# Keys, C and queries turned by TensorE between z's units instead of by VectorE

**Trace summary.** How to read it: one execution, slowest core, us unless ns; L and a number is a source line. 1 busy time by engine, 2 the same in 40 slices (tenths; PEclk the granted TensorE clock), 3 DMA queues, 4 the chain that set the end, 5 groups by cost and what they waited for, 6 DMA issues and landing times.

```text
span 493.6 us, 9780 instructions; the slowest of 8 cores (484.2 to 493.6 us)
## 1 busy us (share of the span) xinstructions
PE 480.6 (97%) x4024; PEld 285.0 (58%) x4024; DVE 311.0 (63%) x696; ACT 195.9 (40%) x404; POOL 41.3 (8%) x54
## 2 busy tenths in 40 slices
PE   8799999999999999999999999999999999999994
PEld 3467753335778777777877784445555722333562
DVE  1655658999787868688786856419702503847903
ACT  4544464043555454545555533135211502232311
POOL 1011121000102011111111111000000000000000
PEclk9999998899999999999999999998999999999998
DMA  7999999994956262634444549999999999999900
GB/s 215 335 341 332 337 341 329 340 339 123 268 227 235 86 232 89 196 125 153 155 155 163 182 155 283 331 340 344 343 338 314 333 341 311 365 319 335 315 8 28
DMA packets 21740, 124.63 MB, mean 252 GB/s; under 512 B 2712, under 2 KB 5272, under 8 KB 9152
## 3 DMA queue, kind: packets, MB, share of 16 engines
q1 hardware_dynamic: 21552, 123.92, 75.3%
q10 hardware_dynamic: 144, 0.08, 0.1%
HBM read 122.28 MB, written 1.71 MB: 251 GB/s over the span
## 4 chain that ended last, share of the span: by engine, by line
PE 92%; DVE 4%; ACT 2%; DMA 1%; issue 1%; DVEq 0%; ACTq 0%
PE psum L410 40%; PE psum L399 8%; PE psum L401 8%; PE psum L400 8%; PE psum L1529 3%; PE psum L1512 2%; PE psum L1494 2%; PE psum L1362 2%; PE psum L1382 1%; PE psum L1538 1%; DMA early<-in_early 1%; PE psum L1389 1%; PE psum L1548 1%; PE psum L1556 1%; PE psum L1398 1%; PE psum L1390 1%
## 5 line engine op out<-in xcount | busy, mean ns | idle before, releaser
L399 PE MATMUL psum<-hp_hi,w_hi 128*128 128x512 f32 x168 | 67.2, 400 | 0.0
L401 PE MATMUL psum<-hp_hi,w_lo 128*128 128x512 f32 x168 | 65.7, 391 | 0.0
L400 PE MATMUL psum<-hp_lo,w_hi 128*128 128x512 f32 x168 | 65.7, 391 | 0.0
L973 DVE SCALAR_TENSOR_TENSOR cv<-raw_c,consts,cv 128x512 f32<-128x512 f32 x72 | 63.7, 885 | 2.6
L410 PE MATMUL psum<-raw_w,own 128*32 128x512 f32 x480 | 57.3, 634 | 0.0
L410 PE MATMUL psum<-raw_w,hn 128*32 128x512 f32 (+1 forms) x384 | 41.8, 589 | 0.0
L1305 DVE STREAM_TRANSPOSE g_raw<-psum 32x128 f32<-32x128 f32 (+1 forms) x72 | 21.9, 304 | 31.2 <-PE psum L410 30.2
L410 PEld LDWEIGHTS psum<-raw_w,own 128*32 128x32 f32 x480 | 15.6, 115 | 36.5 <-issue 36.3
L399 PEld LDWEIGHTS psum<-hp_hi,w_hi 128*128 128x128 f32 x168 | 31.8, 189 | 7.8 <-issue 2.0
L401 PEld LDWEIGHTS psum<-hp_hi,w_lo 128*128 128x128 f32 x168 | 31.7, 189 | 6.8
L400 PEld LDWEIGHTS psum<-hp_lo,w_hi 128*128 128x128 f32 x168 | 31.8, 189 | 5.9
(11 more groups left out here) (277 smaller groups left out, 795.4 us busy)
## 6 DMA issues: line engine op xcount, KB each, us to landing
raw_w<-in_o SPq DMA_DIRECT2D x51, 1024.0 KB, 16.0
raw_w<-in_ada SPq DMA_DIRECT2D x16, 1024.0 KB, 9.6
raw_more<-in_o SPq DMA_DIRECT2D x16, 1024.0 KB, 17.8
raw_w<-in_a SPq DMA_DIRECT2D x8, 1024.0 KB, 20.2
raw_w<-in_w SPq DMA_DIRECT2D x7, 1024.0 KB, 5.1
raw_w<-in_f SPq DMA_DIRECT2D x4, 896.0 KB, 20.0
raw_w<-in_w SPq DMA_DIRECT2D x7, 512.0 KB, 7.4
raw_more<-in_o SPq DMA_DIRECT2D x4, 768.0 KB, 11.7
```

The lines of the kernel that those rows point to most:

```text
L399: pe.matmul(bank(p), wh, hp_hi[:, k, 0:WIN], start=k == 0, stop=False)
L400: pe.matmul(bank(p), wh, hp_lo[:, k, 0:WIN], start=False, stop=False)
L401: mm = pe.matmul(bank(p), wl, hp_hi[:, k, 0:WIN], start=False, stop=k == KB - 1)
L973: ins = dve.scalar_tensor_tensor(out=out, in0=raw[:, k:k + WIN], scalar=cpar[:, t, k:k + 1], in1=out, op0=ALU.mult, op1=ALU.add)
```

**Starting point.**

- time, median of 2 runs: 497.34 us
- the profiled execution's own time: 495.43 us
- its span on the slowest core (core 5): 493.6 us
- spans of the 8 cores: 484.2 to 493.6 us
- granted clock of TensorE, mean of a core: 0.967 to 0.990
- TensorE busy: 480.6 us (97%)
- VectorE busy: 311.0 us (63%)
- ScalarE busy: 195.9 us (40%)
- GpSimd busy: 41.3 us (8%)
- moved by DMA: 124.63 MB, 252 GB/s

**Task.**

```python
h = rmsnorm(x) * (1 + scale1) + shift1
z, xbc, dt, q, k, v, gates = split(h @ w_in)
xbc = silu(causal_dwconv(xbc))          # x, B and C of 8 groups
dt = softplus(dt + bias); A = -exp(a_log)
y_ssm = scan(x * dt, dt * A, B, C, h0) * silu(z)
q, k = partial_rope(q), partial_rope(k)
y_att = sink_softmax(q @ k.T / 8) @ v   # sliding window
m = sigmoid(g_A) * (rmsnorm(y_ssm) @ w_ssm_out) + sigmoid(g_B) * (y_att @ w_att_out)
x = x + gate1 * rmsnorm(m @ w_out)
x = x + gate2 * rmsnorm(channel_mixer(x))
```

**Modification.** VectorE's three turning routines go. TensorE turns the keys (six products) after z's second unit, C (eight) after the third, and the queries (four and four) after the fourth and the fifth. ScalarE copies the results out of PSUM; C's tokens are first gathered in a buffer of their own, `c_tok`, by ScalarE and VectorE. The decay sums are written as one product for each tile and each mask, nine in the code below, where there were six. X0 of group 1 moves from behind z's sixth unit to behind its seventh. At the end of the groups the first unit of the gates goes ahead of the value products of group 6.

```diff
@@ ScalarE @@
                 act.wait_ge(own_used, Z_O)
-                act.activation(q_sb[:, 0:512], psum[:, 0, :], ACT.Copy).then_inc(qc_act, 1)
+                act.wait_ge(zeroed, 3)
+                for bank_, dst, rest in ((0, q_sb[:, 0:512], 0), (2, c_tok[:, 0:512], 2)):
+                    act.activation(dst, psum[:, bank_, :], ACT.Copy).then_inc(qc_act, 1)
+                    act.activation(c_tok[OQ * (rest + 1):OQ * (rest + 2), 512:], psum[0:OQ, bank_, :], ACT.Copy).then_inc(qc_act, 1)
                 act.wait_ge(sfx_done, 1)
                 act.activation(decays[:], psum[:, 4, 0:(TT + 2) * HEADS], ACT.Exp).then_inc(decayed, 1)
-                act.wait_ge(zeroed, 4)
+                for j in range(2):
+                    act.wait_ge(k_turned, j + 1)
+                    act.activation(k_t[:, j, :], psum[:, j, 0:KEYS], ACT.Copy).then_inc(k_t_read, 1)
+                act.wait_ge(c_turned, 1)
+                by_group = psum[:, 3:5, :].rearrange("p a (g t) -> p (a g) t", t=P)
+                act.activation(raw_cc[:], by_group[:, :, P - CB:], ACT.Copy)
+                act.activation(last[:, 24:32, :], by_group[:, :, P - TAPS + 1:], ACT.Copy)
+                act.wait_ge(zeroed, 5)
                 for g in range(GROUPS):
-                    if g % 4 == 0:
-                        act.wait_ge(c_turned, g // 4 + 1)
-                    act.activation(cv_c[:, g, Q0:], raw_cc[:, g, CB - QT:], ACT.Identity, bias=cpar[:, 24 + g, TAPS:TAPS + 1],
+                    act.activation(cv_c[:, g, Q0:], by_group[:, g, Q0:], ACT.Identity, bias=cpar[:, 24 + g, TAPS:TAPS + 1],
                                    scale=cpar[:, 24 + g, TAPS - 1:TAPS]).then_inc(c_read, 1)
-                act.activation(last[:, 24:32, :], raw_cc[:, :, CB - TAPS + 1:], ACT.Copy).then_inc(c_read, 1)
                 split_hi(act, G_S)
+                act.wait_ge(k_ready, 1)
+                for j in range(2):
+                    act.wait_ge(q_turned, j + 1)
+                    act.activation(q_t[:, 4 * j:4 * j + 4, :], psum[:, (2, 0)[j], :].rearrange("p (a b) -> p a b", a=4),
+                                   ACT.Copy).then_inc(q_t_read, 1)
                 split_hi(act, G_S + 1)
@@ VectorE @@
-                turn_keys()
                 dve.wait_ge(own_used, Z_O)
+                dve.wait_ge(zeroed, 3)
                 dve.tensor_copy(q_sb[:, 512:], psum[:, 1, :]).then_inc(qc_dve, 1)
+                dve.tensor_copy(c_tok[2 * OQ:3 * OQ, 512:], psum[0:OQ, 1, :]).then_inc(qc_dve, 1)
...
-                turn_c(2)
-                turn_c(3)
-                turn_queries()
+                dve.tensor_copy(rt[:, 0, 0:1], q_sb[:, 0:1]).then_inc(q_ready, 1)
@@ TensorE @@
-                    pe.matmul(psum[:, 4, 2 * HEADS:4 * HEADS], mask_gt, flat[:, 2 * HEADS:4 * HEADS], start=True, stop=True)
-                    pe.matmul(psum[:, 4, 0:2 * HEADS], mask_gt, flat[:, 0:2 * HEADS], start=True, stop=False)
-                    pe.matmul(psum[:, 4, 0:HEADS], ones[:], da[:, 2, :], start=False, stop=False)
-                    pe.matmul(psum[:, 4, 0:2 * HEADS], ones[:], flat[:, HEADS:3 * HEADS], start=False, stop=True)
+                    for n in range(TT):
+                        out = psum[:, 4, HEADS * n:HEADS * (n + 1)]
+                        after = range(n + 1, TT - 1)
+                        pe.matmul(out, mask_gt, da[:, n, :], start=True, stop=not after)
+                        for m in after:
+                            pe.matmul(out, ones[:], da[:, m, :], start=False, stop=m == TT - 2)
...
+                def turn_keys():
+
+                    pe.wait_ge(k_ready, 1)
+                    pe.wait_ge(qc_act, 4)
+                    pe.wait_ge(qc_dve, 2)
+                    for j in range(2):
+                        for n in range(KT):
+                            mm = pe.transpose(psum[:, j, P * n:P * (n + 1)], k_sb[:, n, P * j:P * (j + 1)], ident)
+                        mm.then_inc(k_turned, 1)
+
+                def turn_c():
+
+                    pe.wait_ge(zeroed, 3)
+                    pe.wait_ge(decayed, 1)
+                    pe.wait_ge(dt_neg, 1)
+                    for g in range(GROUPS):
+                        mm = pe.transpose(psum[:, 3 + g // 4, P * (g % 4):P * (g % 4 + 1)], c_tok[:, P * g:P * (g + 1)], ident)
+                    mm.then_inc(c_turned, 1)
+
+                def turn_queries(j):
+
+                    pe.wait_ge(q_ready, 1)
+                    pe.wait_ge(k_t_read, 1)
+                    for n in range(4):
+                        c = 512 * j + P * n
+                        mm = pe.transpose(psum[:, (2, 0)[j], P * n:P * (n + 1)], q_sb[:, c:c + P], ident)
+                    mm.then_inc(q_turned, 1)
...
                 for k in range(KB):
                     deep_unit(pe, Z_O + k, own_rows, k, 512, HI_BANKS, KB)
                     if k == 0:
                         decay_sums()
-                    if k == 5:
-                        pe.wait_ge(qc_act, 1)
-                        pe.wait_ge(qc_dve, 1)
-                        pe.wait_ge(c_turned, 2)
+                    if k == 1:
+                        turn_keys()
+                    if k == 2:
+                        turn_c()
+                    if k == 3:
+                        turn_queries(0)
+                    if k == 4:
+                        turn_queries(1)
+                    if k == 6:
+                        pe.wait_ge(k_t_read, 2)
+                        pe.wait_ge(q_t_read, 2)
                         weights_by_tokens(pe, 0, G_S)
...
-                values(G - 1)
                 pe.wait_ge(proj_free, PROJS)
                 gate_unit(0)
+                values(G - 1)
                 gate_unit(1)
```

More of the change, by code:

```diff
@@ L192, in build @@
         da = sb("da", [P, TT, HEADS])
+        a_exp = sb("a_exp", [P, HEADS])
         decays = sb("decays", [P, (TT + 2) * HEADS])
-        a_exp = decays[:, 0:HEADS]
         w_end = sb("w_end", [P, TT, HEADS])
@@ L224, in build @@
             raw_c = [sb(f"raw_c{n}", [P, TAPS - 1 + WIN], F32, st) for n in range(2)]
-            raw_ct = sb("raw_ct", [P, GROUPS, OW], F32, st)
-            raw_cc = raw_ct[:, :, OW - CB:]
+            raw_cc = sb("raw_cc", [P, GROUPS, CB], F32, st)
             th = [sb(f"th{n}", [P, WIN], F32, st) for n in range(2)]
         sig = sb("sig", [P, 2 * D])
-        sb("conv_rest", [P, 2 * (TAPS - 1 + WIN) + GROUPS * OW + 2 * WIN - 2 * D + 32])
+        sb("conv_rest", [P, 2 * (TAPS - 1 + WIN) + GROUPS * CB + 2 * WIN - 2 * D + 32])
         g_st = ExitStack()
         cv = sb("cv", [P, 2, 3, WIN], F32, g_st)
+        c_tok = cv[:, 1, 0:2, :].rearrange("p q c -> p (q c)")
         x_dt = sb("x_dt", [P, GC], F32, g_st)
@@ L285, in build @@
         (c_tanh, squared, rooted, rstd_kept, rows_copied, shift_masked, h_hi, w_hi_done, kv_read, g0_taken, proj_free, dt_read, softplus,
-         a_ready, masks_ready, decayed, c_read, c_tanhed, z_tanh, b_read, dec_exp, conv_tanh, exps,
+         a_ready, masks_ready, decayed, k_t_read, q_t_read, c_read, c_tanhed, z_tanh, b_read, dec_exp, conv_tanh, exps,
          probs_ready, p_t_read, att_read, y_squared, x1_squared, o_squared, g_read, g_tanh, f_squared,
@@ L289, in build @@
             sem, "c_tanh squared rooted rstd_kept rows_copied shift_masked h_hi w_hi_done kv_read g0_taken proj_free dt_read softplus "
-            "a_ready masks_ready decayed c_read c_tanhed z_tanh b_read dec_exp conv_tanh exps "
+            "a_ready masks_ready decayed k_t_read q_t_read c_read c_tanhed z_tanh b_read dec_exp conv_tanh exps "
             "probs_ready p_t_read att_read y_squared x1_squared o_squared g_read g_tanh f_squared "
@@ L294, in build @@
         (summed, c_ready, sq_added, root_ready, first_scaled, gain_ready, h_moved, h_lo, halved, mask_scaled, w_lo_done, dt_neg, da_summed, da_ready, k_ready,
-         qc_dve, k_turned, c_turned, q_turned, convolved, silu_done, c_convolved, c_silu, z_moved, z_ready, x_read, cb_masked, dec_ready, s0_ready,
+         qc_dve, q_ready, convolved, silu_done, c_convolved, c_silu, z_moved, z_ready, x_read, cb_masked, dec_ready, s0_ready,
          s_end_ready, maxima, inverted, y_ready, y_scaled, y_t_ready, att_mixed, mixed, o_moved, o_scaled, x1_ready,
@@ L299, in build @@
             sem, "summed c_ready sq_added root_ready first_scaled gain_ready h_moved h_lo halved mask_scaled w_lo_done dt_neg da_summed da_ready k_ready "
-            "qc_dve k_turned c_turned q_turned convolved silu_done c_convolved c_silu z_moved z_ready x_read cb_masked dec_ready s0_ready "
+            "qc_dve q_ready convolved silu_done c_convolved c_silu z_moved z_ready x_read cb_masked dec_ready s0_ready "
             "s_end_ready maxima inverted y_ready y_scaled y_t_ready att_mixed mixed o_moved o_scaled x1_ready "
@@ L303, in build @@
             "mod_normed dve_s".split())
-        const_set, mask_set, decay_mask, mod_added, zeroed, own_kept, edges_set, q_edge = map(
```

(40 more changed lines are left out.)

**Outcome.** The edit cost 0.54% of the run time.

| | before | after |
|---|---|---|
| time, median | 496.14 us (24 runs) | 498.58 us (25 runs) |
| ratio after to before | | 1.0054 (1.0036 to 1.0072), +2.7 us (1.8 to 3.6) |
| profiled execution, span of the slowest core | 495.43 us, 493.6 us | 498.61 us, 496.8 us |
| TensorE busy | 480.6 us | 484.8 us |
| VectorE busy | 311.0 us | 293.1 us |

The busy times are those of core 5, and the ratio is of the runs whose cores all kept their usual clock: the medians hold four slow runs of the changed kernel (511.67 to 544.13 us) too.

What follows compares the result with a forecast made beforehand. The prediction took TensorE to bound the kernel where the change acts. Its terms, +2.8 + 0.7 + 0.4 - 0.7, summed to +3.2 us, 500.5 us; it predicted 500.3 us, range 497.2 to 503.6.

Steps and rivals of the forecast that it cites:

- Turning products on TensorE: On TensorE's own path, turning keys, C and queries should take 0.8 + 0.9 + 1.1 = 2.8 us, switches included.
- Decay sums: On TensorE, nine decay products in place of six, at 0.24 us each, should add 0.7 us.
- New wait for z's gating: Ahead of group 0's turn, VectorE's z work starts about 1.1 us after the last unit, giving 0.4 us of new wait.
- Gates' unit ahead of the values: At group 6's value products, the gates' unit placed ahead hides TensorE's wait, -0.7 us.
- The 19.3 us that leave VectorE buy nothing: VectorE's turning (6.11 + 7.79 + 5.39 us) lies beside a busy TensorE, so removing it gains nothing by itself.
- The clock, named as the way to a better time: Full clock in the two stretches from 86 to 113 us, granted 0.85 to 0.91, would return about 3 us: near 497.3 us.

**Why the prediction was right in its time, and where its steps missed.**

**The main cause.** The change makes the kernel slower because 22 turning products now stand on TensorE, which is never free where they stand, in the stretch from the first decay product to the turn of group 0. They cost 3.44 us: the changed kernel takes 35.93 us for the stretch, and the same kernel with the turning alone given back to VectorE 32.49. The latter took 486.23 us on a chip where the kernel before takes 488.05 (ratio 0.9932), the changed kernel 489.92 on one where it takes 487.78 (1.004). Everything else in the change, taken together, is a gain on those chips. On the chip of the profiles, where most cores are granted about 0.97 of the clock, that was not tried.

**The time.** Forecast 500.3 us from a kernel of 497.34, +3.0; measured +2.7 us (ratio 1.0054, 1.0036 to 1.0072). The forecast's own terms add up to +3.2, 500.5 us.

**Turning products on TensorE, forecast 2.8 us: right in kind, mis-sized.** It is 3.44. The rows from start to start show 3.00; the rest is 0.1 us in each of the four units that a block of turning follows. Doing all 22 twice added 2.45 us, so a product is 0.11 us and a break between unit and turning 0.25. The Trainium skill, "TensorE: Matmul & The Clock Gate", section "Part 4: PE-mode transpose", has about 390 ns for such a product alone and about 275 ns inside one kernel (in bf16). The trace agrees with the second as the length of one record, 279 to 287 ns in f32; but the products of a block overlap, and what one more costs is the 0.11 us. The granted clock was 1.00 through the whole stretch on cores 3 to 7, with the blocks of four to eight lying between units.

**Decay sums, forecast +0.7 us: right.** Nine products take 2.13 us against 1.45 for six, +0.68. **New wait for z's gating, forecast 0.4 us: right**, 0.54 on all eight cores; with X0 put back behind z's sixth unit it is gone and the stretch is 0.63 us shorter.

**Gates' unit ahead of the values, forecast -0.7 us: the wait went, the time mostly didn't.** The wait of 0.7 us ahead of group 6's value products is gone on every core. From group 0's turn to the end, though, core 7, at full clock, gained only 0.3 us (356.6 to 356.3), core 6 0.4, cores 0 and 1 0.1, and on a chip where all cores were granted nearly the full clock it is 354.8 to 355.0 us against 354.9 to 355.1 for the kernel before with X0 alone moved: about 0.1. Each of the group loop's first six rounds is 0.05 to 0.1 us longer in the changed kernel (26.10 against 26.05 us with the turning given back to VectorE, on full-clock cores), 0.4 us in all. Why was not tried.

**"The 19.3 us that leave VectorE buy nothing": this step was wrong.** It rested on the waits of the slowest core alone. With nobody turning the kernel took 484.37 us against 488.05 (ratio 0.9923), and the stretch 31.12 us on every core. On cores 6 and 7 of the profile before, TensorE waited 1.98 us for the low half of X0's weights, which VectorE split only after its turning, and then ran seven or eight of its next products at 0.63 us instead of 0.39, with 0.51 of the clock granted: 34.7 us in all, 3.6 over the work. The Trainium skill, "TensorE: Matmul & The Clock Gate", section "Part 1: The HAM clock gate (the "warmup" mystery)", says that an idle TensorE falls to 1.2 GHz and returns to 2.4 GHz once busy again; the trace of cores 6 and 7 agrees. On cores 4 and 5, which set the end, no such wait shows, since TensorE came later: it was granted 0.90 of the clock between 74 and 86 us, 0.85 between 86 and 98, and about 0.92 from there to X0. The wait comes from two things together, VectorE's turning and X0 standing behind z's sixth unit: with X0 alone moved behind the seventh, VectorE still turning, it was gone from every core, and the kernel took 486.55 us against 487.78.

**The clock, named as the way to a better time, came in part, and hid an error.** In the stretch cores 4 and 5 had 0.93 of the clock before and 1.00 after. Their 32.9 us before hold 1.8 us over the 31.12 us that the same work takes at full clock with no wait, and after nothing is lost to the clock. So there the change adds 35.94 - 31.12 = +4.8 us of work and waits, where the forecast's terms had 3.9 (2.8 + 0.7 + 0.4), and the clock, for which it had no term, returns 1.8: +3.0 us. What the whole kernel gained or lost doesn't follow from that. Behind the stretch, where the forecast had -0.7, the same two cores took 1.7 and 1.8 us longer, granted 0.95 of the clock from 400 to 485 us before and 0.92 after; and ahead of it, where the change leaves TensorE's work as it was, core 5 was 1.6 us earlier and core 4 0.3 later. That the time was met to 0.3 us is therefore in part luck: in one profile of each kernel, the clock and the start move by as much as the change itself. All six cores that were short of clock in the stretch had more of it after (0.89 to 0.93 before, 0.94 to 1.00 after), but whether the change gave it to them or the execution can't be told from one profile of each.

**Why the loss depends on the core.** A core at full clock pays 35.93 - 34.7 = 1.2 us in the stretch, as it loses its wait for the low half of X0's weights. The six that were granted less before pay more, 1.7 to 4.2 us, 3.0 on cores 4 and 5. The timings on the two kinds of chip (1.0054 and 1.004) are too close to show it.

**What to carry to other kernels.**

Work moved from an engine with slack to the one that is never idle costs its full length there, plus a price for each break in the stream: here 22 x 0.11 us and 4 x 0.25. What it frees is worth only the waits that the freed engine caused, so look for these on every core and not on the slowest: a core with a lower clock hides a wait that its neighbours have. And where a wait does exist, try first to move the consumer: placing X0 one unit later, with VectorE still turning, took that wait away for a new one of 0.6 us ahead of group 0's turn and one of 0.6 to 2.9 us for a piece of weights, and the kernel took 0.3% less time; moving the turning to TensorE cost 3.4 us.

**What the runs showed of the hardware.**

- A turning product of 128 by 128 in f32 costs 0.11 us in a block, though its own record is 0.28 us long; a block between units of 32-column products costs 0.25 us on top.
- After 1.98 us without a product the granted clock was 0.51 for the next 3 us; after waits of 2.10 to 2.85 us for weights (three cores in two kernels) it was 0.61 to 0.67 over the next unit. After waits of 0.55 to 1.44 us units took their usual 2.7 us.
- At full clock TensorE outruns the weights in z's units: five units in 13.1 us are 5 MB, about 380 GB/s, where the DMA of the cores that waited moved 330 to 339 GB/s from 86 to 98 us. With X0 alone moved behind the seventh unit every core waited 0.6 to 2.9 us for a piece of z, and with the turning given back to VectorE and nine decay products one core did (2.1 us). With TensorE turning in between, none did.
